# Half-width left products in the block inversion of a chunked recurrence

### What does this kernel compute?

```python
def _rwkv7_step(S, inp):
    r, w, k, v, kk, a = inp
    sa = jnp.einsum('dbhij,dbhj->dbhi', S, -kk)
    S = S * w[..., None, :] + sa[..., None] * (kk * a)[..., None, :] + v[..., None] * k[..., None, :]
    y = jnp.einsum('dbhij,dbhj->dbhi', S, r)
    return S, y
...
    S0 = jnp.zeros((N_DIR, B, H, N, N), f32)
    _, ys = lax.scan(_rwkv7_step, S0, seq)
    y = jnp.moveaxis(ys[:, 0] + jnp.flip(ys[:, 1], axis=0), 0, 1)
```

### Which lines change?

The left product streams, of the columns of X, only the side that the right product of the same level reads; its output is 32 columns for each chunk, in half a PSUM bank, and the copy to SBUF and the tile Y are half as wide. The right product reads all of Y. At the last level, where Y is the stationary operand, the product has 32 output rows instead of 64, and these are written to the partitions that are used.

```diff
@@ -2726,7 +2726,7 @@
         self.ysum = [put(f"ysum{b}", [P, NCH, C7], at) for b, at in enumerate((71680, 113472))]
         self.Bt, self.Kt = put("Bt", [P, 2, NCH, C7], 115520), put("Kt", [P, 2, NCH, C7], 119616)
         self.LT, self.X = put("LT", [P, 2, NCH, C7], 123712), put("X", [P, 2, NCH, C7], 127808)
-        self.Y = put("Y", [P, 2, NCH, C7], 136000)
+        self.Y = put("Y", [P, 2, NCH, C7 // 2], 136000)
         self.MQ = put("MQ", [P, NCH, 2 * C7], 136000)
         self.yp, self.mask = put("yp", [P, NCH, C7], 140096), put("mask", [P, 2, 8, C7], 73728)
         self.wa = [put(f"wa{b}", [P, 2, P], 77824 + 1024 * b) for b in range(2)]
@@ -3011,7 +3011,7 @@
         last.then_inc(*self.done("MV"))
 
     def pe_left(self, pe, k, l, d):
-        out = self.bank(self.y_bank(d))
+        bank = self.y_bank(d)
         if l == 0:
             pe.wait_ge(*self.at("LT", 2 * k + d))
         if l:
@@ -3025,7 +3025,8 @@
             elif k:
                 pe.wait_ge(*self.at("Yc", 10 * k - 2))
         for n in range(NCH):
-            last = self.both(lambda r: out[r, n, :], lambda r: self.LT[r, d, n, :], lambda r: self.X[r, d, n, :])
+            last = self.both(lambda r: self.columns(self.halved(bank)[r, n, :], l), lambda r: self.LT[r, d, n, :],
+                             lambda r: self.side(self.X[r, d, n, :], l, d))
         last.then_inc(*self.done("Y"))
 
     def pe_right(self, pe, k, l, d):
@@ -3044,11 +3045,14 @@
         for n in range(NCH):
             if l < LEVELS - 1:
                 last = self.both(lambda r: self.columns(self.halved(bank)[r, n, :], l),
-                                 lambda r: XT[r, d, n, :], lambda r: self.side(self.Y[r, d, n, :], l, d))
+                                 lambda r: XT[r, d, n, :], lambda r: self.columns(self.Y[r, d, n, :], l))
             else:
-                last = self.both(lambda r: self.columns(self.halved(bank)[r, n, :], l), lambda r: self.Y[r, d, n, :],
+                last = self.both(lambda r: self.columns(self.halved(bank)[self.new_rows(r, d), n, :], l), lambda r: self.Y[r, d, n, :],
                                  lambda r: self.side(XT[r, d, n, :], l, 1 - d))
         last.then_inc(*self.done("Z"))
+
+    def new_rows(self, r, d):
+        return slice(r.start + d * C7 // 2, r.start + (d + 1) * C7 // 2)
 
     def pe_turn(self, pe, k, what, banks, name):
         src = what[k % 2]
@@ -3181,7 +3185,7 @@
         act.wait_ge(*self.at("Y", 10 * k + 2 * l + d))
         if l:
             act.wait_ge(*self.at("Z", 10 * k + 2 * (l - 1) + d))
-        self.c.nc.scalar.activation(self.Y[:, d, :, :], self.bank(self.y_bank(d)), ACT.Copy).then_inc(*self.done("Yc"))
+        self.c.nc.scalar.activation(self.Y[:, d, :, :], self.halved(self.y_bank(d)), ACT.Copy).then_inc(*self.done("Yc"))
 
     def act_prepare(self, act, p, s):
         nc, u = self.c.nc, self.u
```

### What did one profiled run look like?

The page is one execution under the profiler, slowest core; times in us unless marked ns, Lnnn a source line. Parts: engine busy times, 40 slices in busy tenths (PEclk is TensorE's granted clock), DMA queues, the critical chain, the costliest instruction groups (busy, mean ns, idle before and its releaser), DMA issues.

```text
span 2921.0 us, 43018 instructions
## 1 busy us (share of the span) xinstructions
PE 2863.0 (98%) x19334; PEld 2365.6 (81%) x19334; DVE 1467.3 (50%) x1431; ACT 1085.4 (37%) x1176; POOL 174.8 (6%) x94
## 2 busy tenths in 40 slices
PE   9999999999999999999999999999998998999998
PEld 7787788888889888888888888788877886888886
DVE  6766553443454544343454344555666555544432
ACT  5554532222454732222342223442244432332222
POOL 1002110000100010000110000330000000100001
PEclk9999999999999999999999999999999999999999
DMA  4220022323222022223222233321240003222222
GB/s 148 73 76 2 30 87 101 101 90 119 101 90 87 30 87 88 100 101 108 101 98 90 101 103 112 112 80 65 87 133 4 3 5 133 87 101 101 98 98 79
DMA packets 44887, 249.06 MB, mean 85 GB/s; under 512 B 8443, under 2 KB 12283, under 8 KB 17184
## 3 DMA queue, kind: packets, MB, share of 16 engines
q1 hardware_dynamic: 43552, 242.11, 24.2%
q10 hardware_dynamic: 1152, 4.19, 0.4%
HBM read 237.90 MB, written 8.39 MB: 84 GB/s over the span
## 4 chain that ended last, share of the span: by engine, by line
PE 91%; DVE 5%; ACT 3%; issue 1%; DMA 0%; POOL 0%; SPq 0%; DVEq 0%; ACTq 0%
PE ps L667 75%; PE ps L2909 6%; PE ps L1522 1%; PE ps L2493 1%; PE ps L2203 1%; PE ps L3961 1%; PE ps L2477 1%; PE ps L3944 1%; PE ps L3973 1%; PE ps L2174 0%; PE ps L3083 0%; DVE wlo L274 0%; DVE gdn_conv L1147 0%; ACT whi L268 0%; PE ps L426 0%
## 5 line engine op out<-in xcount | busy, mean ns | idle before, releaser
L274 DVE TENSOR_TENSOR wlo<-wraw,whi 128x2048 fp32r<-128x2048 f32 x210 | 486.5, 2317 | 911.0 <-ACT whi L268 906.9
L268 ACT ACTIVATE whi<-wraw 128x2048 fp32r<-128x2048 f32 x210 | 402.1, 1915 | 900.1 <-PE ps L667 900.1
L667 PE MATMUL ps<-ffn_xh,whi 128*128 128x512 f32 x1408 | 549.2, 390 | 0.2 <-DVE wlo L274 0.2
L667 PE MATMUL ps<-ffn_xh,wlo 128*128 128x512 f32 x1408 | 547.8, 389 | 0.0
L667 PE MATMUL ps<-ffn_xl,whi 128*128 128x512 f32 x1408 | 547.8, 389 | 0.0
L667 PEld LDWEIGHTS ps<-ffn_xh,whi 128*128 128x128 f32 x1408 | 264.3, 188 | 57.0 <-DVE wlo L274 1.0
L667 PEld LDWEIGHTS ps<-ffn_xl,whi 128*128 128x128 f32 x1408 | 264.3, 188 | 55.6 <-issue 0.7
L667 PEld LDWEIGHTS ps<-ffn_xh,wlo 128*128 128x128 f32 x1408 | 264.3, 188 | 54.7
L667 PE MATMUL ps<-ffn_uh,whi 128*128 128x512 f32 x704 | 274.1, 389 | 0.0
L667 PE MATMUL ps<-ffn_uh,wlo 128*128 128x512 f32 x704 | 273.9, 389 | 0.0
L667 PE MATMUL ps<-ffn_ul,whi 128*128 128x512 f32 x704 | 273.9, 389 | 0.0
(11 more groups left out here) (518 smaller groups left out, 4485.9 us busy)
## 6 DMA issues: line engine op xcount, KB each, us to landing
wraw<-in_weights SPq DMA_DIRECT2D x211, 1024.0 KB, 4.9
gates_kept<-gates_tmp ACTq DMA_DIRECT2D x8, 512.0 KB, 4.1
mix_gate<-gates_kept SPq DMA_DIRECT2D x8, 512.0 KB, 11.2
h<-in_x SPq DMA_DIRECT2D x4, 512.0 KB, 8.3
mix_y<-hz_kept SPq DMA_DIRECT2D x2, 1024.0 KB, 6.4
out<-out SPq DMA_DIRECT2D x4, 512.0 KB, 3.1
wraw<-in_weights SPq DMA_DIRECT2D x2, 512.0 KB, 6.7
ple_raw<-in_p SPq DMA_DIRECT2D x4, 256.0 KB, 5.2
```

What stands on the lines that cost most here:

```text
L268: c.nc.scalar.activation(c.whi[:, j % 2, :], c.wraw[:, j % 2, :], ACT.Copy).then_inc(c.hi_ready, 1)
L274: c.nc.vector.tensor_tensor(c.wlo[:, j % 2, :], c.wraw[:, j % 2, :], c.whi[:, j % 2, :].bitcast(F32), ALU.subtract).then_inc(c.lo_ready, 1)
L667: last = nc.tensor.matmul(pair[:, m, :], a, b, start=opens and n == 0 and wa + xa == 0, stop=closes and n == len(ks) - 1 and wa == 1)
```

### How long did it take before?

| | |
|---|---|
| time, median of 3 runs | 2919.19 us (2918.95 to 2919.5) |
| time of the profiled execution | 2922.75 us |
| span of the profiled execution | 2921.0 us |
| TensorE (PE) busy | 2863.0 us, 98% |
| weight loads (PEld) busy | 2365.6 us, 81% |
| VectorE (DVE) busy | 1467.3 us, 50% |
| ScalarE (ACT) busy | 1085.4 us, 37% |
| granted TensorE clock, whole span | 0.997 |
| recurrence, 2245 to 2290 us: PE busy, granted clock | 42.20 of 45 us, 0.89 |
| recurrence, 2290 to 2340 us: PE busy, granted clock | 45.15 of 50 us, 1.00 |

### What was predicted before the run?

In the recurrence TensorE was taken to set the pace, its chain of waits running mostly through small products. Gains of 0.4 + 0.5 + 1.7 = 2.6 us gave 2916.6 us, range 2912.5 to 2920.5.

### Did it help?

Run time went up by 0.62%.

The changed kernel takes 2937.3 us (median of 4 runs, 2936.06 to 2942.38) against 2919.07 us before: a ratio of 1.0062, 95% interval 1.0051 to 1.0074. It is slower by 18 us.

What follows compares the result with a forecast made beforehand.

Steps and rivals of the forecast that it cites:

- Columns are not what a small product pays for: Left products in the recurrence: the 64x64 weight load is the likelier limit; halving the columns of 40 gains some 0.4 us.
- The narrower copies of Y: ScalarE's copies of Y: from 597 to about 385 ns, 8.5 us of ScalarE; no TensorE wait ends on them.
- ScalarE's other work: Work standing behind the copies of Y in ScalarE's queue: counted as a gain of 0.5 us.
- The last product: Last product, weights 64 to 32 columns: 3.4 us if load limits, nothing if fixed instruction cost; 1.7 us taken.
- The forecast's way to the slower side: Recurrence: shorter products leave TensorE waiting on VectorE more often, clock low some 10 us more; costs 5 us, giving 2922 us.

### Why was the prediction wrong?

The forecast was 2916.6 us, faster by 2.6 us, with a chance of 3% for slower by over 0.2%; it came to 2937.3 us, 18 us slower.

**The main cause.** Streaming 32 instead of 64 columns in the inversion's left products lets TensorE's granted clock fall from 1.00 to 0.50 for some 57 us of the recurrence, against 10 us in the profiled execution before. This one edit alone made the kernel before, at 2919.4 us, take 2945.0 us; the changed kernel without it takes 2916.4 us. The narrow stream thus costs 2937.3 - 2916.4 = 21 us, by the clock. Of the 15.0 us by which the span in the trace is longer, 10.8 lie in the inversion for the first pair of heads, where there are no sequential steps between the products: from the first left product to the first sequential step it is 43.0 us, and 32.2 us before.

**Columns are not what a small product pays for: held at full clock.** The forecast read that a left product of 64 columns took 0.94 us and a right one of 32 took 0.93 us. After, the 32-column left product takes 0.93 us (for instance 2406.72 to 2407.65). So the 0.01 us for each product, 0.4 us in all, was the right size at full clock; what the forecast missed is that the columns had a price of another kind, in the clock.

**The narrower copies of Y: held.** 385 ns by interpolation, 384 ns measured; TensorE did not wait for them before and does not now. The 0.5 us that the forecast put down to ScalarE's other work no run measures apart.

**The last product: the mechanism held, its size came out near partly by luck.** The weight load was held to be the limit, worth 3.4 us in all, and half of that, 1.7 us, was counted because VectorE must still copy the result. Two last products went from 1.87 to 1.24 us, which for all eight is 2.5 us instead of 3.4. In the run with the left products at 64 columns, where all four pairs of heads have these products at full clock, the stretch from the last left product to the product of B with the identity fell from 2.80 us to 2.31 to 2.39 us, 1.9 us in four: part of the gain was lost ahead of the last product, where the distance grew by some 0.1 us. The Trainium skill, "TensorE: Matmul & The Clock Gate", Part 2, states that the time of a weight load scales with the count of its columns; the trace agrees in direction, but the products with half the columns of weights take two thirds of the time here.

**The step that failed** is the sum itself: it held the clock fixed and had no term for it, though the profile before showed a stretch at 0.89; the term that was left out came to 21 us. The forecast's way to the slower side did name the granted clock, but tied it to more waiting of TensorE for VectorE and gave it 10 us more at half rate, 5 us of time. In the profiles it was 47 us more, and it did not come from longer waits: the one in which the clock first falls is 1.19 us, and 1.26 us before the change, and TensorE's busy time from the first left product to that wait's end is the same (6.03 of 7.22 us, against 6.04 of 7.30). No new gap was needed; with the same waits, the narrower stream was enough. The row that could have raised the chance was in view: in the kernel before, the clock already fell once in a stretch of these small products. That it had little to spare there is a reading of this row, not something that a run shows by itself.

The two levels seen, 1.00 and 0.50, are those that the Trainium skill, "TensorE: Matmul & The Clock Gate", Part 1, gives: 2.4 GHz when busy and 1.2 GHz otherwise. The same part of the Trainium skill says that the gate follows how busy TensorE has been; here the busy time ahead of the fall was the same with and without it, so that share in the profile does not tell the two apart. What exactly the gate looks at, these runs do not settle.

Without the narrow stream, the rest of the change gives 2919.4 - 2916.4 = 3.0 us (by the 95% interval of the ratio 1.2 to 6.7 us), where the forecast had 0.5 + 1.7 = 2.2 us for it: 1.9 us by the last product, the rest not told apart.

### What carries over to other kernels?

Where a small product is limited by its weight load, as here, the columns that it streams can be all but free at full clock (0.94 us with 64, 0.93 us with 32); taking away columns that nobody uses then gains next to nothing and can cost the clock. Before thinning work on TensorE, look at the granted clock by stretches of some microseconds: if it dips anywhere already, forecast a fall as a main case and price it by the records issued at either level, not by busy time. And take the profiled execution as one of several: 18 of 25 runs of the kernel before read a clock of 0.998 or 0.999 over the span, and its profiled execution, with the dip, 0.997.

### What did the runs show of the hardware that was not expected?

TensorE's clock stood at half rate for 34 us while matmuls were under way for 31 of them (92%), most of it in products of 32 streamed columns, towards the end two in each 4.2 us. At half rate such a product of 32 records takes some 1.7 us instead of 0.93, and its weight loads are busy for 1.83 us instead of 1.02, so they slow with the clock. The six profiles hold nine falls, and each comes in a wait of TensorE for VectorE of about 1 us (0.97 to 1.24 us) or at most 1.5 us after its end; but the same waits pass without a fall elsewhere, in the kernel with 64 columns in both products all of them. No run shows whether 32-column products without such waits would keep the clock. Which runs fall, and how often, varies without any change of the code: with the left products at 64 columns in the first pair of heads alone, ten runs lay between 2917.6 and 2933.1 us, in the order of their clocks over the span, 0.998 to 0.992.
